# Modulation of a diffusion trunk in sections of 1024 columns, the next layer's weights loaded by Pool, gates read back from memory

**Profiler page.** One profiled execution on the slowest core, in us unless ns is written; L12 is line 12 of the kernel. 1 busy time (PEld: TensorE's weight loads), 2 busy tenths in 40 slices (PEclk: granted clock), 3 DMA queues, 4 the chain that ended last, 5 costly groups with the idle time before them and its releaser, 6 DMA issues.

```text
span 1245.2 us, 29856 instructions
## 1 busy us (share of the span) xinstructions
PE 1128.4 (91%) x12442; PEld 763.6 (61%) x12442; DVE 551.2 (44%) x1151; ACT 410.9 (33%) x772; POOL 30.9 (2%) x52
## 2 busy tenths in 40 slices
PE   4799987899999998999995896889999999999993
PEld 2698877655555556757763895765555555555541
DVE  0443375453444433343435567446334444444435
ACT  3433233233333322232224344323333333333331
POOL 2200010000000000000000100000000000000000
PEclk9799898999999999999998897979999999999997
DMA  9998536499999989533334552447999999800000
GB/s 314 340 311 266 178 108 258 154 391 383 384 408 404 394 326 385 208 132 109 104 125 148 141 180 89 163 176 267 400 372 409 401 406 405 326 2 2 2 2 34
DMA packets 141828, 299.14 MB, mean 240 GB/s; under 512 B 9038, under 2 KB 89086, under 8 KB 141694
## 3 DMA queue, kind: packets, MB, share of 16 engines
q1 hardware_dynamic: 137728, 287.42, 62.6%
q0 software_dynamic: 2800, 7.82, 2.2%
q10 hardware_dynamic: 1168, 2.00, 0.5%
HBM read 496.05 MB, written 2.49 MB: 400 GB/s over the span
## 4 chain that ended last, share of the span: by engine, by line
PE 86%; DVE 6%; ACT 2%; SPq 2%; issue 2%; DMA 1%; DVEq 0%; ACTq 0%
PE ps L1578 83%; PE ps L1581 3%; SPq L649 2%; DMA slab<-in_w_in_even 1%; DVE slab L1098 1%; DVE temp L1241 1%; DVE small L1243 1%; DVE temp L1240 1%; ACT hi_main L782 0%; DVE x_lo L1103 0%; ACT temp L910 0%; DVE temp L1118 0%; DVE small L1116 0%; DVE slab L1352 0%; ACT slab L831 0%
## 5 line engine op out<-in xcount | busy, mean ns | idle before, releaser
L1578 PE MATMUL ps<-slab 128*32 128x256 f32 (+2 forms) x7792 | 553.6, 424 | 10.8 <-issue 8.1
L1578 PEld LDWEIGHTS ps<-slab 128*32 128x32 f32 (+1 forms) x7792 | 288.0, 112 | 261.0 <-issue 146.6
L1452 DVE SCALAR_TENSOR_TENSOR o_lo<-ps,ex,o_hi 128x512 fp32r<-128x512 f32 x192 | 143.7, 750 | 173.1 <-ACT o_hi L959 168.5
L959 ACT ACTIVATE o_hi<-ps,ex 128x512 fp32r<-128x512 f32 x192 | 132.2, 688 | 208.8 <-PE ps L1578 198.1
L944 ACT ACTIVATE slab<-ps 128x128 f32<-128x128 f32 x96 | 26.7, 278 | 279.7 <-PE ps L1578 279.7
L1434 DVE TENSOR_TENSOR ex<-slab,ps 128x128 f32<-128x128 f32 x96 | 27.6, 288 | 200.7 <-ACT slab L944 200.7
L1578 PE MATMUL ps<-pick_at,x_hi 128*128 128x256 f32 x384 | 106.9, 311 | 0.7 <-ACT slab L916 0.4
L1578 PEld LDWEIGHTS ps<-pick_at,x_hi 128*128 128x128 f32 x384 | 72.1, 188 | 39.6 <-issue 36.7
L1578 PE MATMUL ps<-pick_at,x_lo 128*128 128x256 f32 x384 | 95.6, 281 | 0.0
L1042 DVE TENSOR_TENSOR lo_main<-slab,hi_main 128x2048 fp32r<-128x2048 f32 x30 | 68.7, 2291 | 59.6 <-ACT hi_main L782 59.5
L1352 DVE COPY slab<-ps 128x512 f32<-128x512 f32 x96 | 66.4, 692 | 61.4 <-PE ps L1578 61.4
(11 more groups left out here) (234 smaller groups left out, 1102.4 us busy)
## 6 DMA issues: line engine op xcount, KB each, us to landing
slab<-in_exp_w_gate SPq DMA_DIRECT2D x256, 512.0 KB
slab<-in_exp_w_up SPq DMA_DIRECT2D x256, 512.0 KB
slab<-in_exp_w_down SPq DMA_DIRECT2D x256, 512.0 KB
slab<-in_w_mod SPq DMA_DIRECT2D x31, 1024.0 KB, 8.4
temp<-in_w_mod SPq DMA_DIRECT2D x17, 1024.0 KB, 6.9
slab<-in_w_in_even SPq DMA_DIRECT2D x12, 1024.0 KB, 8.1
slab<-in_w_in_odd SPq DMA_DIRECT2D x10, 1024.0 KB, 5.8
slab<-in_w_out_even SPq DMA_DIRECT2D x4, 1024.0 KB, 5.6
```

What stands on the lines that cost most here:

```text
L959: nc.scalar.activation(o_hi[:, c * 512:(c + 1) * 512], ps[:, 6 + c, :], ACT.Copy, scale=slot_gate[:, j % 2:j % 2 + 1]).then_inc(o_hi_out, 1)
L1452: V.scalar_tensor_tensor(out=o_lo[:, cols], in0=ps[:, 6 + c, :], scalar=slot_gate[:, j % 2:j % 2 + 1], in1=o_hi[:, cols].bitcast(F32), op0 ...
L1578: return nc.tensor.matmul(out, w, x, start=start, stop=stop)
```

**Old kernel.**

- median of three runs: 1251.04 us
- the profiled execution's own time: 1247.04 us
- its span, first to last instruction: 1245.2 us
- TensorE busy: 1128.4 us, 91% of the span
- VectorE busy: 551.2 us, 44%
- ScalarE busy: 410.9 us, 33%
- Pool busy: 30.9 us, 2%
- mean granted TensorE clock: 0.951
- moved by DMA: 299.14 MB
- share of TensorE in the chain that ended last: 86%

**Computes.**

```python
def adaln(cond, w_mod, b_mod):
    m = jax.nn.silu(cond) @ w_mod + b_mod
    return jnp.split(m, 6, axis=-1)
def modulate(x, shift, scale):
    return x * (1.0 + scale) + shift
def post_norm(x, y, gate, g, b):
    return layer_norm(DEEPNORM_ALPHA * x + (1.0 + gate) * y, g, b)
```

**Change tried.** A unit is now a quarter of the 1024 rows and all 1024 columns of a section, still 1 MB and eight matmuls of 256 moving columns, in pieces of 4 KB. The four column groups hold four blocks of 256 columns, and the four units of a section accumulate in PSUM (layer 0) or in two or three steps in `rows_sum` (layer 1). VectorE copies the rows without a bias, `fold` turns them for all six sections in 32 matmuls of 32 weight columns and 2 moving columns, and `section_feat` adds the bias on partitions. The biases of both layers come in one load of 12 rows, turned once by eight small transposes at the start. Gates, too, become columns on partitions. Pool stores them in memory and loads them back into `z` as a broadcast to 128 partitions; `gate_spread`, `spread` and ScalarE's copies go away.

In layer 0, units 8 to 15 follow the first eight projection units, and units 16 to 23 (ATT_MODS) stand inside the attention. Section 5 is turned behind the second output unit. Layer 1's 24 units move from passes 24 to 47 into passes 32 to 46, two in a pass for sections 0 to 2 and the first half of the others, one in a pass otherwise; turnings stand in passes 34, 36, 38, 41, 44 and 47. Pool loads them, into three buffers. At the start ScalarE's queue issues the conditioning first and the tokens last. The diff, cut to what the text speaks of:

```diff
+NEXT_GROUPS = [(s, q) for s in range(3) for q in ((0, 1), (2, 3))] + [(s, q) for s in range(3, 6) for q in ((0, 1), (2,), (3,))]
+NEXT_FROM = ARRAYS - len(NEXT_GROUPS) - 1
+NEXT_UNITS = [(s, q, NEXT_FROM + i) for i, (s, group) in enumerate(NEXT_GROUPS) for q in group]
+NEXT_FOLD = {NEXT_FROM + i + 1: s for i, (s, group) in enumerate(NEXT_GROUPS) if group[-1] == 3}
+NEXT_RAW = 3
...
-FIRST_MODS = [(0, n) for n in range(8)]
-IN_MODS = [[[(0, 8 + n)] for n in range(11)] + [[(0, 19), (0, 20)]], [[]] * 10]
-NORM_MODS = [[(0, n) for n in range(21, 24)], []]
+FIRST_MODS = list(range(8))
+IN_MODS = [[[8 + n] for n in range(8)] + [[]] * 4, [[]] * 10]
+ATT_MODS = [list(range(16, 24)), []]
...
+def section_bank(s):
+    return (4, 5, 6, 7, 4, 5)[s]
...
+        next_third = sb("next_third", [P, 2, D])
...
-        next_raw = [T(4096, KC, UNIT), pf[:, 3 * D:3 * D + KC * UNIT].rearrange("p (k n) -> p k n", k=KC)]
+        next_raw = [T(4096, 2, D), pf[:, 3 * D:5 * D].rearrange("p (k n) -> p k n", k=2), next_third[:, :, :]]
...
+        def mod_source(l, s, q):
+            return A["w_mod"][l].rearrange("(p k) n -> p k n", k=KC)[:, 2 * q:2 * q + 2, s * D:(s + 1) * D]
...
+            def load_mod(m):
+                own = m - len(FIRST_MODS)
+                sp.wait_ge(main_used, mod_unit(own if own < MOD_RAW else m - MOD_RAW) + 1)
+                sp.dma_start(mod_raw(m), mod_source(0, m // 4, m % 4)).then_inc(mod_loaded[own % MOD_RAW], 16)
...
-            def load_next(l, n):
-                if n > 1:
-                    sp.wait_ge(next_mm, n - 1)
-                    sp.wait_ge(next_out, n - 1)
-                else:
-                    sp.wait_ge(sh_done, l)
-                    sp.wait_ge(mod_rows_out, len(MODS))
-                cols = slice(n * UNIT, (n + 1) * UNIT)
-                sp.dma_start(next_raw[n % 2], A["w_mod"][l].rearrange("(p k) n -> p k n", k=KC)[:, :, cols]) \
-                    .then_inc(next_loaded[n % 2], 16)
-                sp.dma_start(b_rows[0:G, n % 2, :], A["b_mod"][l:l + 1, cols].partition_broadcast(G)).then_inc(next_bias[n % 2], 16)
...
+            def load_next(l, u):
+                if u >= NEXT_RAW:
+                    pool.wait_ge(next_mm, u - NEXT_RAW + 1)
+                elif u == 0:
+                    pool.wait_ge(down_mm, 2 * ((l - 1) * ARRAYS + NEXT_FROM - 1))
+                s, q, _ = NEXT_UNITS[u]
+                pool.dma_start(next_raw[u % NEXT_RAW], mod_source(l, s, q)).then_inc(next_loaded[u % NEXT_RAW], 16)
+            def keep_gate(l, n):
+                if l == 0:
+                    pool.wait_ge(section_ready, 3 * (n + 1))
+                else:
+                    pool.wait_ge(next_feat, 3 * (n + 1))
+                pool.dma_start(gate_dram[l, n].rearrange("g (p k) -> p g k", k=KC), gate_feat[:, n]).then_inc(gate_kept, 16)
+            def load_gate(l, n):
+                pool.wait_ge(gate_kept, 16 * (2 * l + n + 1))
+                for g in range(G):
+                    pool.dma_start(z[:, g, :], gate_dram[l, n, g:g + 1].partition_broadcast(P)).then_inc(gate_in[g], 16)
...
+                load_gate(l, 0)
...
+                keep_gate(l, 1)
                 pool.wait_ge(normed, (2 * l + 1) * G)
+                load_gate(l, 1)
                 load_norm(l, 1)
+                for u in range(MOD_UNITS if l + 1 < DEPTH else 0):
+                    load_next(l + 1, u)
...
+            act.dma_start(bias_rows, A["b_mod"].rearrange("l (s n) -> (l s) n", s=6)).then_inc(mod_bias_in, 16)
+            act.dma_start(early, A["shape_consts"][:, KEPT_N:EARLY_END]).then_inc(early_in, 16)
+            act.dma_start(x_tok[:, 0, :], A["x_prompt"][0]).then_inc(x_in, 16)
+            act.dma_start(x_tok[:, 1, :], A["x_sample"][0]).then_inc(x_in, 16)
...
-            def gate_copy(l, g):
-                if (l, g) == (0, 0):
-                    act.wait_ge(stored, 16 * 4)
-                act.wait_ge(gates_mm, G * l + g + 1)
-                a = gate_bank(l, g)
-                nc.scalar.activation(z[:, g, :], ps[:, a:a + 2, :].rearrange("p a b -> p (a b)"), ACT.Copy) \
-                    .then_inc(gate_copied, 1)
...
-                    if 3 <= j < 7:
-                        g, c = (j - 3) // 2, (j - 3) % 2
-                        act.wait_ge(spread_mm, 4 * l + j - 2)
-                        act.wait_ge(normed, G * 2 * l + g + 1)
-                        nc.scalar.activation(z[:, g, c * 512:(c + 1) * 512], ps[:, bank, :], ACT.Copy).then_inc(spread_out, 1)
...
+            def section_feat(l, s, bank, at):
+                out = mod_feat[:, 2 * (s // 3) + s % 3] if s % 3 < 2 else gate_feat[:, s // 3].rearrange("p g k -> p k g")
+                return V.tensor_tensor(out, ps[:, bank, at:at + KC * G].rearrange("p (k g) -> p k g", k=KC),
+                                       along(bias_feat[:, 6 * l + s], G), ALU.add)
+            def section_rows(s):
+                dve.wait_ge(main_used, mod_unit(4 * s + 3) + 1)
+                if s > 1:
+                    dve.wait_ge(section_t, s - 1)
+                V.tensor_copy(rows_sum[:, s % 2], ps[:, section_bank(s), 0:UNIT]).then_inc(section_rows_out, 1)
+            def section_out(s):
+                dve.wait_ge(section_t, s + 1)
+                dve.wait_ge(mod_bias_ready, 1)
+                section_feat(0, s, section_bank(s), UNIT).then_inc(section_ready, 1)
...
+            def next_rows(j, bank):
+                s, group = NEXT_GROUPS[next_group(j)]
+                dve.wait_ge(next_mm, sum(at <= j for _, _, at in NEXT_UNITS))
+                rows, src = rows_sum[:, s % 2], ps[:, bank, 0:UNIT]
+                if group[0] == 0:
+                    V.tensor_copy(rows, src).then_inc(next_out, 1)
                 else:
-                    V.scalar_tensor_tensor(out=out, in0=src, scalar=K("plus"), in1=b_rows[:, n % 2, :],
-                                           op0=ALU.add, op1=ALU.add).then_inc(next_out, 1)
-            def next_fold_out(n, bank):
-                sec, q = n // SEC, n % SEC
-                if sec % 3 < 2:
-                    k = FOLDED.index(n)
-                    dve.wait_ge(next_fold, k + 1)
-                    rows = slice(COL * q, COL * (q + 1))
-                    V.tensor_copy(mod_feat[rows, 2 * (sec // 3) + sec % 3].rearrange("p k g -> p (k g)"),
-                                  ps[rows, bank, TOK:TOK + KC * G]).then_inc(next_feat, 1)
+                    V.tensor_tensor(rows, rows, src, ALU.add).then_inc(next_out, 1)
+            def next_section_out(j, bank):
+                s = NEXT_FOLD[j]
+                dve.wait_ge(next_fold, s + 1)
+                dve.wait_ge(gate_kept, 16 * 2)
+                section_feat(1, s, bank, TOK).then_inc(next_feat, 1)
...
-            def fold(rows, bank):
+            def fold(rows, bank, at):
                 v = rows.rearrange("r (p k) -> r k p", k=KC)
                 for k in range(KC):
-                    ins = mm(ps[:, bank, G * k:G * k + G], v[:, k], K("fold"), True, True)
-                ins.then_inc(mod_t, 1)
+                    for t in range(4):
+                        ins = mm(ps[COL * t:COL * (t + 1), bank, at + G * k:at + G * k + G], v[:, k],
+                                 K("fold")[:, G * t:G * (t + 1)], True, True)
+                return ins
...
+            def mod_rows(w, q, bank, first, last):
+                for i in range(2):
+                    for t in range(4):
+                        ins = mm(ps[COL * t:COL * (t + 1), bank, 0:UNIT], cond_pad[:, 2 * q + i, :],
+                                 w[:, i, t * UNIT:(t + 1) * UNIT], first and i == 0, last and i == 1)
+                return ins
...
-            def spread(l, i, bank):
-                g, c = i // 2, i % 2
-                mm(ps[:, bank, :], K("pick")[:, g * P:(g + 1) * P], gate_row[:, 1, c * 512:(c + 1) * 512], True, True) \
-                    .then_inc(spread_mm, 1)
...
+            def next_mods(j, bank):
+                if j in NEXT_FOLD:
+                    pe.wait_ge(next_out, j - NEXT_FROM)
+                    fold(rows_sum[:, NEXT_FOLD[j] % 2], bank, TOK).then_inc(next_fold, 1)
+                these = [u for u, unit in enumerate(NEXT_UNITS) if unit[2] == j]
+                for u in these:
+                    pe.wait_ge(next_loaded[u % NEXT_RAW], 16 * (u // NEXT_RAW + 1))
+                    mod_rows(next_raw[u % NEXT_RAW], NEXT_UNITS[u][1], bank, u == these[0], u == these[-1]).then_inc(next_mm, 1)
...
-                    mods(FIRST_MODS[:6])
+                    pe.wait_ge(mod_bias_in, 16)
+                    v = bias_rows.rearrange("r (p k) -> r k p", k=KC)
+                    for k in range(KC):
+                        ins = turned(ps[:, 6, 6 * DEPTH * k:6 * DEPTH * (k + 1)], v[:, k], K("ident", 6 * DEPTH)[:, 0:6 * DEPTH])
+                    ins.then_inc(mod_bias_t, 1)
+                    mods(FIRST_MODS[:5])
+                    section_fold(0)
+                    mods(FIRST_MODS[5:6])
...
```

(31 more changed lines are left out.)

284 lines of the change are left out of this document (90 added, 194 removed).

**Forecast.** The prediction took TensorE's own instructions to bound the expert passes, which fill most of the span. Its terms summed to -33.7 us, so 1213.3 us against the profiled time and, with 4.0 us added, a median of 1217 us, range 1201 to 1239.

**Outcome.** The kernel now needs 3.9% less time.

The changed kernel takes 1202.84 us (median of four, 1198.84 to 1205.01) against 1251.11 us for the kernel before beside it: ratio 0.961, 95% interval 0.9579 to 0.9641. The prediction on record was 1217 us, range 1201 to 1239.

A forecast was written before the change was run, and what follows sets the result against it.

The forecast's parts named there:

- rival (b): Whole kernel: narrow turning matmuls run wholly side by side and the awake clock carries the router; 1203 us, chance 0.15.
- F: Cost of the new turning of one section, 32 narrow matmuls in four column groups: 2.2 us, bounds 0.97 and 3.9.
- Last 24 passes: Layer 0's last 24 passes: 20.9 us for units plus 6F = 13.2 us, no waiting; -11.5 us.
- Rival (d): Passes 33 to 38: Pool's loads landing over 10.8 us after issue stop TensorE; 1272 us at 20 us landings, chance 0.04.
- Passes 0 to 8: Expert passes in both layers: gate spreads gone from four passes a layer, 8 x 1.06 us; -8.4 us.
- Rival (e): Freed matmuls only uncover expert loads holding the passes and attention waiting for modulation loads; 1235 us, chance 0.10.
- Layer 0's projections: Layer 0's projections: fewer modulation units, cheaper turnings without the wait, no slow clock behind them; -11.3 us.
- Start: Before the first projection matmul: 4 KB modulation rows move faster than 1 KB rows; -4.5 us, ends 0 and -8.
- Layer 0's attention: Layer 0's attention: higher clock and no gate spread, against added modulation units and load waits; -1.3 us, ends -5 and +6.
- Router and norm: Layer 0's norm and router: -0.3 us on the path, but router matmuls slow to layer 1's 6.93 us, +3.3 us.
- The gate spread of layer 1: Layer 1's attention: one gate spread on the path goes away; -1.9 us.

**Why the prediction was right, and where its steps were off.**

The direction, the list of the places where time goes, and the range were right; the likeliest time was 14 us too long. What came was rival (b), "wholly side by side", with its 1203 us, to which I had given 0.15. So the measured time lies near the low end of the range, where the lower bound of one term carried it. By the steps:

- **F, the price of a turning.** Taken as 2.2 us, measured 0.98 in a pass and 1.1 elsewhere, its lower bound. This is the term that was mis-sized. Over six passes it is 7.3 us of the 8.4 us by which the last 24 passes beat their forecast, and over the two turnings of the projections and those of attention and output projection up to 1.2 us each, about 11 to 12 of the 14 us. The step that failed was the choice of the nearest row: the sixteen weight loads in 0.59 us belong to matmuls of 256 columns, which go four at a time at 0.22 us a record, and follow their pace; 0.037 us was no price of a load. The 64 loads of a turning pass with their matmuls in 1.0 to 1.1 us, 0.016 to 0.017 us each. The row with the matmuls in one group, 0.12 us each, divided by four groups (32 x 0.12 / 4 = 0.97 us), would have been the better reading. The other errors partly cancel: +2.4 us at the start and +3.3 in layer 1's attention against -2.6 in layer 0's way to pass 0 and -4.2 in layer 1's projections and its way to pass 0.
- **The Trainium skill's rule** ("TensorE: Matmul & The Clock Gate", on what overlaps) that a weight load overlaps running matmuls only when the row group differs would have put F at its upper end. All these tiles use all rows and only the column group differs, and 32 matmuls took 1.1 us when neighbours were in different groups and 3.3 when they were in the same. Column groups are enough for the overlap, here.
- **Last 24 passes.** "20.9 and 6F, no waiting" held: two units cost 1.73 us, one 0.88, no wait for a load is left (waits of 0.7 us for VectorE stand in the last passes of both kernels), and putting units back into primary passes brought 9.7 us of waits and +11.8 us. The old term was misread: of its 9.2 us of waiting 7.5 were waits and 1.7 the lower clock behind one of them, which changes nothing in the sum, since both went. Rival (d), Pool's loads late, needed a landing of over 10.8 us; by the median they landed in 5.5 to 6.5.
- **Passes 0 to 8.** -8.4 predicted, -8.5 measured: matmuls off a full TensorE are time off the span. Rival (e) fell with this; the transfers at 407 GB/s did not hold the passes.
- **Layer 0's projections.** -11.3 predicted, -14.4 measured; 2.2 to 2.4 us of the gap are two turnings at 1.0 to 1.1 instead of 2.2, the rest, under 1 us, is unassigned. That a shorter turning leaves no slow stretch behind was right, and the reordered turning shows the other case.
- **Start.** The mechanism, 4 KB rows at 408 instead of 348 GB/s, is shown; the size was off: -2.1 instead of -4.5. The run with 1 KB rows gives 2.4 to 3.0 us for it, its further issues included. I had added 1 us for gaps of the early queue that did not close, and had reckoned all of the transfer at 409 GB/s: between 4 and 16 us the changed kernel moves only 296 to 361 GB/s with engines at 0.91 to 1.15, and from 30 to 35 us, with the projection's 1 KB rows in the mixture, 336.
- **Layer 0's attention.** -1.3 predicted, -2.0 in the profile, which was a lucky one: ten others with the same code there took 25.9 to 29.7 us, -1.9 to +1.8 against the one execution of before. TensorE waits 1.2 to 3.1 us there for a modulation load, for which the prediction had left room at its upper end, and the length goes with this wait and with the clock: 25.8 to 26.1 us with waits of 1.2 to 1.5 us and the clock at 1.00 throughout (four profiles), 28.3 to 29.7 us with waits of 2.6 to 3.1 us and a mean clock of 0.88 to 0.94 (four); the other three lie between, with one of the two. Why the load comes later in some executions is open.
- **Router and norm.** The prediction took the clock that a layer shows in one execution for a property of its code: "layer 0 will look like layer 1", +3.3. Measured +0.7 (layer 0's router matmuls take 3.94 us, not the 6.9 that I expected), and in layer 1, whose instructions there are the same, -3.0 in one execution and 0 in the next; its router matmuls took 3.68 us where they had taken 6.93. Layer 0 took 28.4 to 29.6 us in all eight profiles with its code there. The added matmuls show that idle time ahead of these stretches takes the clock down; which stretch of layer 1 then meets the low level differs from one execution to the next.
- **The gate spread of layer 1.** -1.9 predicted, 0 by the profiles that match in their clock (23.90 and 23.98 us).

**What to carry to other kernels.**

Bound a narrow matmul by its neighbours' column groups: side by side in four groups it costs a quarter to a third of what it costs in one, and the order of two loops decides it. When TensorE bounds a stretch, move extra work to where the DMA engines are empty, whoever issues it. Before a few us between two profiles are explained, run the same kernel twice: stretches with idle time carry the clock's own spread, and filling the idle time with matmuls that fit inside it, counted in matmuls and not in records, gained 12 us here.

**What was new of the hardware.**

- 32 fp32 matmuls of 32 weight columns and 2 moving columns, with their weight loads, take 1.0 to 1.1 us when they go round the four column groups and 3.3 to 3.45 us when eight of a group follow each other.
- Such a slow turning takes the granted clock from 1.00 to 0.50 although the engine shows as busy throughout (0.50 from 521 to 523 us behind it); the fast one leaves it at 1.00.
- In passes that TensorE otherwise fills, a wait of 2.5 us was followed by the lower clock once in each of two profiles and cost 1.7 us beyond its length (6.49 us for 72 records instead of 4.81); the other waits there, 0.3 to 2.6 us, were not.
- The granted clock in layer 1's norm and router differs between executions of the same program (0.50 then 1.00, or 0.66 then 0.50), worth 3 us; with the idle time filled that stretch took 27.3 us, and 25.5 in the best case.
- 1 KB rows move at 348 GB/s where 4 KB rows move at 408, in the same place of the same program.
